# One layer of a gated hybrid decoder in float32: six more 1024-wide products in seven block products each

## The diff under test

The products with w_ob, u, g_b, g_a, w_oa and w_out, in this order, join the 8 of the feed-forward part: a list of 14 products, each in 7 block products of 96 matmuls (28 quarters). v takes the place of g_b between attention and decode attention. Normalised x, the product with w_ob and the gated sum are written to DRAM and read back (`xn_keep`, `o_keep`, `h_keep`). The sums of weight blocks are no longer made by DVE but by DMAs that POOL issues and that add to their destination, from one on-chip buffer to another, 1 MB each, four per product; the pattern of sums is another, with five weight loads per product instead of four. The mixing stage stands inside the last quarters of the w_ob product; squares of v are summed by ACT row by row out of the transposed tile in PSUM, and POOL makes the inverse root tile by tile, where before POOL added squares by channel block and a matmul by ones summed them. The norm ahead of w_up takes its squares from ACT and POOL, and its small matmuls stand after the first and second quarters of the second block product of w_up.

The core of the diff:

```diff
+        NM = 6 + 2 * NC
         HALVES = 14 * NM
+        G_OB, G_U, G_GB, G_GA, G_OA, G_OUT, G_UP = range(7)
+        down = [g for g in range(G_UP + 1, NM, 2)]
+        up = [g for g in range(G_UP, NM, 2)]
+        in_place = [G_OUT] + down
+        adds_up = [G_OUT] + down
+        late = [G_OB, G_U, G_OUT, G_UP] + down
+        by_act = [G_U, G_GB, G_GA, G_OUT] + up
+        by_dve = [G_U, G_GB, G_OA] + up
+        x_of = [b_all, xn, xn, xn, mix, h_t] + [xf, r_f] * NC
+        c_of = [gate, gate, gate, gate, h_t, res] + [r_f, res] * NC
+        w_of = [(w_ob, 0, 0), (w_in, 0, OU), (w_in, 0, OGB), (w_in, 0, OGA), (w_oa, 0, 0), (w_out, 0, 0)]
+        for c in range(NC):
+            w_of += [(w_up, 0, c * D), (w_down, c * D, 0)]
...
-            with sp.Fori(0, NG // 2) as gp:
-                for g2_ in range(2):
-                    j, g, s = gp * 6 + 3 * g2_, gp * 2 + g2_, g2_ % 2
-                    load(j, s, [(raw[:, s, :, half * HD:(half + 1) * HD],
-                                 w_in[:, ds(g * HD + col, HD)].rearrange("(k p) n -> p k n", p=P))
-                                for half, col in ((0, OK), (1, OVA))])
-                    load_block(j + 1, 1 - s, w_in, 0, g * 2 * P + OQ)
-                    load_block(j + 2, s, w_in, 0, g * 2 * P + P + OQ)
-
-            for j0, w, col in ((JB, w_in, OGB), (JW, w_ob, 0)):
-                with sp.Fori(0, KT // 2) as i:
-                    for s in range(2):
-                        load_block(i * 2 + j0 + s, s, w, 0, i * 2 * P + s * P + col)
-
-            for j0, col in ((JC, OV), (JD, OU)):
-                with sp.Fori(0, KT // 2) as i:
-                    for s in range(2):
-                        load_block(i * 2 + j0 + s, s, w_in, 0, i * 2 * P + s * P + col)
-
-            with sp.Fori(JE // 2, JE // 2 + KT) as h:
-                load_block(h * 2, 0, w_in, 0, (h - JE // 2) * P + OGA)
-                load_block(h * 2 + 1, 1, w_oa, 0, (h - JE // 2) * P)
+            for g in range(NG):
+                j, s = 3 * g, g % 2
+                load(j, s, [(raw[:, s, :, half * HD:(half + 1) * HD],
+                             w_in[:, g * HD + col:(g + 1) * HD + col].rearrange("(k p) n -> p k n", p=P))
+                            for half, col in ((0, OK), (1, OVA))])
+                load_block(j + 1, 1 - s, w_in, 0, g * 2 * P + OQ)
+                if g == 0:
+                    for t in range(NTOK):
+                        r = ROWS[t]
+                        sp.wait_ge(xn_ready, t + 1)
+                        sp.dma_start(xn_keep[:, toks(t)].rearrange("(k p) t -> p k t", p=P),
+                                     xg[:, t % 3, :, 0:r]).then_inc(xn_kept[t % 3], 16)
+                load_block(j + 2, s, w_in, 0, g * 2 * P + P + OQ)
...
+        FIN = {4: (0,), 5: (1,), 10: (2,), 11: (3,), 12: (4,), 13: (5, 6)}
+
+        def finished(g, w):
+
+            return [(g - 1, 7)] * (w == 0 and g > 0) + [(g, m) for m in FIN.get(w, ())]
+
...
+            def keep_and_fetch(g, m):
+
+                if g == G_OB:
+                    sp.wait_ge(*c_moved(g, m))
+                    sp.dma_start(keep_half(o_keep, m), c_half(gate, m)).then_inc(o_kept, 16)
+                elif g in (G_GB, G_OA):
+                    sp.wait_ge(*dve_done(g, m))
+                    if m + 1 < 8:
+                        load_og(g, m + 1)
+                    if g == G_GB:
+                        sp.dma_start(keep_half(h_keep, m), c_half(gate, m)).then_inc(h_kept[m // 2], 16)
...
+                    if w == 3:
+                        sp.wait_ge(wp_split, 14 * g + 4)
+                        sp.wait_ge(s3_in, 16 * (g + 1))
+                        load_quarter(g, "11 again")
+                    if w == 7 and g + 1 < NM:
+                        sp.wait_ge(wp_split, 14 * g + 8)
+                        sp.wait_ge(s2_in, s2_count(g))
+                        load_quarter(g + 1, "12")
+                    if w == 9 and g + 1 < NM:
+                        sp.wait_ge(wp_split, 14 * g + 10)
+                        sp.wait_ge(s1_in, 16 * (g + 1))
+                        load_quarter(g + 1, "11")
+                    if w == 10 and g + 1 < NM:
+                        sp.wait_ge(s4_in, 16 * (g + 1))
+                        load_quarter(g + 1, "21")
+                    if w == 11 and g + 1 < NM:
+                        sp.wait_ge(wp_split, 14 * g + 12)
+                        load_quarter(g + 1, "22")
...
+                    if w == 12 and g + 1 < NM:
+                        sp.wait_ge(wp_split, 14 * (g + 1))
+                        load_quarter(g + 1, "s2")
...
+            def add_s3(g):
+                pool.wait_ge(*wb_loads(g, "21"))
+                pool.wait_ge(*wb_loads(g, "11"))
+                pool.dma_start(buffer(g, "21"), buffer(g, "11"), accum_op=ALU.add).then_inc(s3_in, 16)
+
+            def add_s2(g):
+                pool.wait_ge(*wb_loads(g, "s2"))
+                pool.wait_ge(s3_in, 16 * (g + 1))
+                pool.dma_start(buffer(g, "s2"), buffer(g, "21"), accum_op=ALU.add).then_inc(s2_in, 16)
+
+            def add_s4(g):
+                pool.wait_ge(s2_in, s2_count(g))
+                pool.wait_ge(wp_split, 14 * g + 2)
+                pool.dma_start(buffer(g, "12"), buffer(g, "s2"), accum_op=ALU.add).then_inc(s4_in, 16)
+
+            def add_s1(g):
+                pool.wait_ge(*wb_loads(g, "22"))
+                pool.wait_ge(*wb_loads(g, "11 again"))
+                pool.dma_start(buffer(g, "11"), buffer(g, "22"), accum_op=ALU.add).then_inc(s1_in, 16)
+
+            def add_square(m):
+                pool.wait_ge(sq_ready, m + 1)
+                th = C_ORDER[m // 2][1]
+                acc = sq_acc[:, :, th * HT:(th + 1) * HT]
+                nc.gpsimd.tensor_tensor(acc, acc, sq_tmp[:, :, :], ALU.add).then_inc(sq_added, 1)
...
+                pool.wait_ge(v_sq, t + 1)
+                chain.link(nc.gpsimd.tensor_scalar(var[0:r, t:t + 1], ssq[0:r, t:t + 1], 1.0 / D, EPS, ALU.mult, ALU.add))
+                nc.gpsimd.tensor_tensor(rstd[0:r, t:t + 1], var[0:r, t:t + 1], mhalf[0:r, 0:1],
+                                        ALU.pow).then_inc(v_rstd, 1)
+            for g in range(1, NM):
+                if g not in (G_U, G_UP):
+                    add_s3(g)
+                if g != G_UP:
+                    add_s2(g)
+                add_s4(g)
+                add_s1(g)
...
+                if g == G_OB and w == 13:
+                    for t in range(NTOK):
+                        r, bank = ROWS[t], 2 * (t % 2)
+                        act.wait_ge(vt_turned, t + 1)
+                        if t >= 2:
+                            act.wait_ge(mixed, t - 1)
+                        nc.scalar.activation(vn[0:r, t % 2, :].rearrange("p (a b) -> p a b", a=2), ps[0:r, bank:bank + 2, :],
+                                             ACT.Square, accum_out=ssq[0:r, t:t + 1]).then_inc(v_sq, 1)
...
+            def finish_a(m):
+
+                dve.wait_ge(*act_done(G_U, m))
+                a_ = c_half(mix, m)
+                tt(a_, a_, c_half(gate, m), ALU.mult).then_inc(fin_v, 1)
+
+            def finish_gb(m):
+
+                dve.wait_ge(*act_done(G_GB, m))
+                dve.wait_ge(og_in, 16 * (m + 1))
+                c = c_half(gate, m)
+                tt(c, c, og[:, :, :], ALU.mult).then_inc(fin_v, 1)
+
+            def finish_oa(m):
+
+                dve.wait_ge(*c_moved(G_OA, m))
+                dve.wait_ge(*act_done(G_GA, m))
+                c = c_half(h_t, m)
+                chain.link(tt(c, c, c_half(gate, m), ALU.mult))
+                dve.wait_ge(og_in, 16 * (8 + m + 1))
+                tt(c, c, og[:, :, :], ALU.add).then_inc(fin_v, 1)
...
+            def scale_v(t):
+
+                r, bank = ROWS[t], 2 * (t % 2)
+                dve.wait_ge(v_rstd, t + 1)
+                dve.wait_ge(v_sq, t + 1)
+                nc.vector.scalar_tensor_tensor(
+                    out=vn[0:r, t % 2, :].rearrange("p (a b) -> p a b", a=2), in0=ps[0:r, bank:bank + 2, :],
+                    scalar=rstd[0:r, t:t + 1], in1=gv_row[0:r, :].rearrange("p (a b) -> p a b", a=2),
+                    op0=ALU.mult, op1=ALU.mult).then_inc(vn_ready, 1)
+
+            def move_mixed(t):
+
                 r, bank = ROWS[t], 4 + 2 * (t % 2)
                 dve.wait_ge(mixed, t + 1)
+                bias = bb[:, :, :] if t < NBLK else bb[:, :, 0:1].to_broadcast([P, GS, r])
...
+                   bias, ALU.add).then_inc(mix_ready, 1)
...
-            def w_sum3(g, q):
-
-                for name in ("11", "21"):
-                    dve.wait_ge(*wb_loads(g, name))
-                a11, a21 = w_source(g, 1, q), w_source(g, 3, q)
-                tt(a21, a21, a11, ALU.add).then_inc(s_added, 1)
-
-            def w_sum2(g, q):
-
-                dve.wait_ge(*wb_loads(g, "22"))
-                dve.wait_ge(s_added, 8 * g + 1 + q)
-                tt(w_source(g, 2, q), w_source(g, 4, q), w_source(g, 3, q), ALU.add).then_inc(s_added, 1)
-
```

(222 more changed lines are left out.)

650 lines of the change are left out of this document (226 added, 424 removed).

## What the kernel has to compute

```python
xn = rmsnorm(x, ln1_g)
u, v, q, k, va, ga, gb = split(xn @ w_in)      # widths 1024, 1024, 1024, 256, 256, 1024, 1024
u = gelu(u); v = gelu(v)
# branch A, chunks of 128 positions, 8 channel groups
vn = rmsnorm(v, sgu_norm_g)
a = u * (tril(sgu_w[g]) @ vn + sgu_b[g])
# branch B: 16 query heads, 4 kv heads, window 128, sinks, distance penalty
b = sink_attend(q, k, va)                       # 8 decode rows attend to a cache of 128
h = sigmoid(ga) * (a @ w_oa) + sigmoid(gb) * (b @ w_ob)
x = x + h @ w_out
x = x + square(relu(rmsnorm(x, ln2_g) @ w_up)) @ w_down     # w_up 1024x4096, w_down 4096x1024
y = rmsnorm(x, lnf_g)
# outputs: y, the last 128 keys and values, and vn of the decode rows
```

## Where the time went without the edit

| What | Value |
|---|---|
| Median of 3 runs | 1668.5 us (1665.49 to 1670.14) |
| The profiled execution | 1669.86 us, span 1667.8 us |
| Granted clock of the profiled execution, mean | 0.982 |
| PE busy | 1618.1 us (97%) |
| DVE, ACT, POOL busy | 958.2 us (57%), 650.5 us (39%), 187.3 us (11%) |
| Chain that ended last, by line | PE L1617 38%, PE L1368 33%, PE L1382 10% |
| DMA moved | 93.65 MB, 56 GB/s over the span |
| Issue to landing of a 1024 KB weight load (w_up; w_down) | 5.4 us; 5.0 us (median) |
| One 128x1024 sum of weight blocks on DVE | 1.22 us |

### Profiler output for the unedited kernel

One profiled execution on the slowest core, in us unless ns is written; L12 is line 12 of the kernel. 1 busy time (PEld: TensorE's weight loads), 2 busy tenths in 40 slices (PEclk: granted clock), 3 DMA queues, 4 the chain that ended last, 5 costly groups with the idle time before them and its releaser, 6 DMA issues.

```text
span 1667.8 us, 27863 instructions
## 1 busy us (share of the span) xinstructions
PE 1618.1 (97%) x11686; PEld 1583.4 (95%) x11686; DVE 958.2 (57%) x1225; ACT 650.5 (39%) x979; POOL 187.3 (11%) x151
## 2 busy tenths in 40 slices
PE   5999999999999999999999999999999999999998
PEld 5988888899999989999999999999999999999997
DVE  4465464216872232321114328898789888988996
ACT  6465565323113222222223224543553355335533
POOL 6122222100002250001102210000000000000001
PEclk7999999999999979999999999999999999999999
DMA  5411011201121101111113310202020202111102
GB/s 190 140 40 27 16 38 29 78 26 51 38 77 38 51 1 42 47 51 50 42 46 140 98 54 6 97 26 77 27 77 27 76 26 77 33 70 51 64 1 102
DMA packets 105434, 93.65 MB, mean 56 GB/s; under 512 B 15928, under 2 KB 84536, under 8 KB 105304
## 3 DMA queue, kind: packets, MB, share of 16 engines
q1 hardware_dynamic: 97552, 80.29, 15.0%
q10 hardware_dynamic: 7784, 11.95, 2.1%
HBM read 83.46 MB, written 10.85 MB: 57 GB/s over the span
## 4 chain that ended last, share of the span: by engine, by line
PE 88%; DVE 4%; ACT 3%; issue 1%; DMA 1%; POOL 1%; SPq 1%; DVEq 0%; ACTq 0%; POOLq 0%
PE ps L1617 38%; PE ps L1368 33%; PE ps L1382 10%; PE ps L1351 2%; ACT prob L663 1%; PE ps L1428 1%; PE ps L1583 1%; DVE prob L946 1%; PE ps L1446 1%; POOL prob L510 1%; DMA raw<-in_w_in 1%; DVE y_t L1340 1%; DVE b_lo L1044 1%; DMA cv<-in_cache_v_win 1%; DVE w_lo L896 1%
## 5 line engine op out<-in xcount | busy, mean ns | idle before, releaser
L1617 PE MATMUL ps<-xp_hi,wp_hi 128*128 128x258 f32 x1792 | 363.3, 284 | 3.5 <-DVE wp_lo L1141 3.5
L1617 PE MATMUL ps<-xp_lo,wp_hi 128*128 128x258 f32 x1792 | 363.7, 284 | 0.0
L1617 PE MATMUL ps<-xp_hi,wp_lo 128*128 128x258 f32 x1792 | 363.1, 284 | 0.0
L1617 PEld LDWEIGHTS ps<-xp_hi,wp_hi 128*128 128x128 f32 x1792 | 279.5, 191 | 4.0 <-issue 3.0
L1617 PEld LDWEIGHTS ps<-xp_hi,wp_lo 128*128 128x128 f32 x1792 | 280.1, 191 | 0.0
L1617 PEld LDWEIGHTS ps<-xp_lo,wp_hi 128*128 128x128 f32 x1792 | 279.3, 190 | 0.0
L592 ACT ACTIVATE wp_hi<-wbuf 128x1024 fp32r<-128x1024 f32 x112 | 118.8, 1061 | 311.1 <-PE ps L1617 285.8
L896 DVE TENSOR_TENSOR w_lo<-raw,w_hi 128x1024 fp32r<-128x1024 f32 x68 | 94.5, 1389 | 169.2 <-ACT w_hi L592 166.7
L1141 DVE TENSOR_TENSOR wp_lo<-wbuf,wp_hi 128x1024 fp32r<-128x1024 f32 x112 | 137.3, 1226 | 50.5 <-ACT wp_hi L592 50.3
L1382 PE MATMUL ps<-xn_hi,w_hi 128*128 128x344 f32 x480 | 159.8, 333 | 0.0
L1382 PE MATMUL ps<-xn_hi,w_lo 128*128 128x344 f32 x480 | 155.4, 324 | 0.0
(11 more groups left out here) (195 smaller groups left out, 2540.3 us busy)
## 6 DMA issues: line engine op xcount, KB each, us to landing
raw<-in_w_in SPq DMA_DIRECT2D x88, 256.0 KB, 3.2
wbuf<-in_w_up SPq DMA_DIRECT2D x16, 1024.0 KB, 5.4
wbuf<-in_w_down SPq DMA_DIRECT2D x16, 1024.0 KB, 5.0
x_keep<-x_t ACTq DMA_DIRECT2D x1, 4128.0 KB, 13.1
x_stage<-in_x_prompt SPq DMA_DIRECT2D x8, 512.0 KB, 7.6
raw<-in_w_ob SPq DMA_DIRECT2D x16, 256.0 KB, 3.0
raw<-in_w_oa SPq DMA_DIRECT2D x16, 256.0 KB, 3.0
raw<-in_w_out SPq DMA_DIRECT2D x16, 256.0 KB, 3.2
```

Source lines behind the costliest of these rows:

```text
L1617: last = mm(ps[:, 2 * p + b, 0:HN], w[:, (2 * n + p // 2) % 2, k, p % 2 * P:(p % 2 + 1) * P], x[n % 2][:, k, b * HN:(b + 1) * HN], start=( ...
```

## Measured

The kernel now needs 1.3% less time.

The kernel takes 1645.9 us after the change (median of 4 runs, 1644.8 to 1649.6), beside 1669.3 us for the kernel before in the same series. The ratio is 0.9869 with a 95% interval of 0.9853 to 0.9885: faster by 23 us (1.3%), where 57 us were forecast.

A forecast was written before the change was run, and what follows sets the result against it. TensorE was taken to bound the kernel before and after, so matmul count and pace decide. 1668.5 - 58 (six products) - 6 (feed-forward entry) + 8 (start, returns, first weights) gave about 1612 us, range 1592 to 1640.

The forecast's parts named there:

- Six products save 58 us, from 157.5 and 120.5 ns a matmul: Six 1024-wide products turned from jobs into block products: 90.7 us each becomes 81.0 us, saving 58 us in all.
- The mixing stage takes about 40 us again: Mixing stage: sums by ones go, but nine tiles at about 3.8 us each take 40 us, so no gain.
- The entry of the feed-forward part gains 6 us: Feed-forward entry: of 11.6 us beyond matmul pace, mostly waiting for inverse root and sums, about 6 us should go.
- Start, returns and first weights cost 8 us together: Normalised x stores at the start, single-buffer returns ending g_b and w_oa, first w_ob weights: 8 us added together.
- VectorE, relieved of the weight sums, should not hold anything up: DVE, busy 299 of 350 us in block products and relieved of weight sums, should hold nothing up.
- The adding DMAs would slow the kernel if one took 25 us: Weight sums: at 25 us instead of roughly 10, 14 products wait some 8 us each, about 1720 us; slower: chance 0.08.

## Afterwards

### Why the prediction was right in direction and wrong in size

The main cause of the measured outcome: six products in block form save 60 us of TensorE, and 44 us of waits that the change itself brings take most of it back. 30.6 us of them come with the returns, the reads of a stored product from DRAM in eight parts through one on-chip buffer at the ends of g_b and w_oa; with seven of eight returns left out the kernel took 1615.4 us instead of 1645.9. 13.7 us are the stores of normalised x at the start; without them it took 1632.3 us, and without both 1602.0 us. That last is 64 us faster than the kernel before in the same series (1665.6 us): the 60 us, and a few from the mixing stage and small waits.

- *Six products save 58 us, from 157.5 and 120.5 ns a matmul.* Right: undisturbed products take 81.0 us where jobs took 91.0, 60 us in all. A block product has 672 matmuls for 576, a sixth more, and each takes 120.5 ns for 157.5, so a ninth is gained where the count of multiplications would give an eighth.
- *The mixing stage takes about 40 us again.* Nearly right: about 36.6 us, where it was 40.4. The 18 sums by ones are gone, and TensorE now waits for the scaled tile instead (7.1 us in five waits).
- *The entry of the feed-forward part gains 6 us.* Wrong: from its first matmul to the end of the kernel it takes 677.1 us, 676.5 before. The first w_up product still takes 93.6 us, 92.6 before, against the 81.0 of an undisturbed one, at a granted clock of 0.96; its sums by ones moved behind the first block product's quarters and still stand in the chain, 5.5 us. No run changed this part, so why the rest stayed is open.
- *Start, returns and first weights cost 8 us together.* This is the step that failed. The mechanism was named, one buffer for the returns and stores that slow the start, but its size was put at 8 us without a working and measured 44. The returns cost 30.6 us. By the chain of waits they come one after another, each with 1.2 us of VectorE beside 3.7 to 13.6 us of DMA, and three of the eight fall in the last of a product's 14 steps and the first of the next (`FIN` puts finishes 5 and 6 into the same step and 7 right behind). Two things make single returns long. The longest, the seventh of w_oa, took 13.6 us with 5 MB ahead of it in the same queue; with the residual (4 MB) and the next weight block (1 MB) issued behind it, it landed in 3.6 us, though the late residual took most of this back and the kernel's 1642.0 us are not clear of the 1645.9. The sixth of w_oa took 8.35 us, and with adding DMAs of an eighth of their size 3.7. What a second buffer would give was not measured. The start cost 13.7 us, and rows of the kernel before pointed there: its TensorE was idle for 18 of the first 40 us, so it was waiting on that chain already. The first weights of w_ob cost next to nothing: TensorE waits for 0.7 us in all in the first 65 us of that product.
- *VectorE, relieved of the weight sums, should not hold anything up.* Wrong in kind. It is busy for only 65% of the span, and still TensorE waits for it for 17.8 us at once: it stood idle for 13.8 us at the returns of g_b and for 18.7 us at those of w_oa, with the moves and splits that TensorE needs behind in its program. A share of busy time says nothing of an engine that stands in order before a DMA.
- *The adding DMAs would slow the kernel if one took 25 us.* This did not come about: they land in 7.6 us, median, 12.9 at most, and the steady products keep 81.0 us. They are not free, though: with an eighth of each the kernel took 1631.7 us, 14.2 us less, most of it in stretches that already waited for DMAs, and VectorE's idle time at the returns fell from 32.5 to 20.3 us. So part of these 14.2 us is the same time as the 30.6 us of the returns.

The two long returns of w_oa agree with what the Trainium skill says on its page "DMA: Bandwidth & Descriptors", section "Queues, rings and completion order": on each DMA engine descriptors are consumed in ring order, and the engine takes turns between the queues that have work for it. Here the 5 MB ahead in the same queue made the seventh return of 3.6 us one of 13.6, and narrowing the adding DMAs in the other queue left it at 13.4; the sixth, with only a 1 MB weight block ahead of it in its own queue, went from 8.35 to 3.7 us when the other queue's DMAs were narrowed.

### What to carry to other kernels

When a change spills a tensor and reads it back, price the return where it is used: how many buffers it comes through, what stands ahead of it in its queue, and which engine stands in order before it with other work behind. A gain in matmuls is as sure as a pace read from two stretches of the trace, but small loads through one buffer are priced by rounds, each with what stands ahead of it and what runs beside it, and not by their own bytes. Ahead of the first matmuls, where the page shows TensorE half idle, a store with a wait on it goes onto the path; here nine of them, at 3.4 to 7.4 us from issue to landing, cost 13.7 us.

### What the runs showed of the hardware beyond expectation

A DMA from one on-chip buffer to another that adds to its destination moves 1 MB in 7.6 us (median of 57), beside 5.5 us for a plain 1 MB load of w_up in the same run; with an eighth of each, 128 KB, it still takes 3.5 us. Moving 59.8 MB so, on a queue that takes 18.5% of the DMA engines' time, left TensorE's pace in steady products as it was, 81.0 us each. And a wait costs more than its idle time: in the w_out product TensorE was idle for 17.8 us, and the product took 19.2 us more than an undisturbed one, at a mean granted clock of 0.91.
